# Spreading the last two experts one by one, and moving the spread of a pair behind the gathers

### What does this kernel compute?

```python
for gi in range(N_EXPERT_GROUPS):
    hdn = (jax.nn.silu(jnp.einsum('nd,edf->nef', xt, w_gate[gi]))
           * jnp.einsum('nd,edf->nef', xt, w_up[gi]))
    hdn = hdn * comb[:, gi, :, None].astype(hdn.dtype)
    y = y + jnp.einsum('nef,efd->nd', hdn, w_down[gi])
...
out = rmsnorm(h, norm_final_w)
return out[:, N_META:]
```

### Which lines change?

A spread of an earlier pair is made behind the second piece of the gather, ahead of the down product, instead of between gate and up. Experts 30 and 31 are no longer a pair: each gets its own share matrix, built twice side by side so that it fills 128 rows after the transpose, and its result stays as the down product left it, with the two column halves in two halves of the partitions (one copy of 128x512). Each is spread by products with K=64: expert 30's first two between up 31 and the transposes of the middle of 31, its other two behind those transposes, and expert 31's four behind the last down product.

```diff
-YS = 2 * EXPERTS - 1
+YS = 2 * EXPERTS - 2
+GIVES = PAIRS + 1
+ALONE = (EXPERTS - 2, EXPERTS - 1)
...
-        share = xgT[:, 0, 0, :]
+        shares = xgT[:, 0, 0, :], xgT[:, 0, 1, :]
+        yalone = ysb[:, 0:512], ysb[:, 512:D]
...
+                    if e in ALONE:
+                        nc.scalar.activation(yalone[g], pb[7], ACT.Copy).then_inc(S("ysb"), 1)
+                    else:
+                        for half in range(2):
...
+                def weights(a, b, turned_before):
+
+                    if again or a:
+                        dve.wait_ge(S("givep"), turned_before)
+                    for t in range(TT):
+                        for f, e in enumerate((a, b)):
+                            ins = V.tensor_scalar(hotw[:, t, f, :], iota_c[:], plan[:, e, t:t + 1], plan[:, e, TT + t:TT + t + 1], ALU.is_equal, ALU.mult)
+                    ins.then_inc(S("hotw"), 1)
...
+                    if e == EXPERTS - 1:
+                        weights(e, e, GIVES * ps + PAIRS)
...
                     if g == 0:
...
+                        weights(e, e if e in ALONE else e + 1, GIVES * ps + i)
...
+                    if e in ALONE:
+                        dve.wait_ge(S("givep"), GIVES * ps + PAIRS + g)
+                        V.tensor_copy(shares[g], pb[6][:, FF // 2:FF // 2 + TT * P]).then_inc(S("give"), 1)
...
-                dve.wait_ge(S("y"), experts + EXPERTS)
-                V.tensor_copy(ysb[SLOTS:2 * SLOTS, 512:1024], pb[7][SLOTS:2 * SLOTS, :]).then_inc(S("ysb_side"), 1)
...
-                def spread_last():
-
-                    pe.wait_ge(S("give"), pairs + PAIRS)
-                    pe.wait_ge(S("ysb"), YS * (ps + 1))
-                    for t in range(TT):
-                        for half in range(2):
-                            if half == 1:
-                                pe.wait_ge(S("ysb_side"), 1 * ps + 1)
-                            ins = T.matmul(pb[2 * t + half], share[:, t * P:(t + 1) * P], ysb[:, half * 512:(half + 1) * 512],
-                                           start=False, stop=True, skip_group_check=True)
+                def spread_alone(g, t):
+
+                    pe.wait_ge(S("give"), GIVES * ps + PAIRS + g)
+                    pe.wait_ge(S("ysb"), YS * (ps + 1) - 1 + g)
+                    for half in range(2):
+                        rows = slice(half * SLOTS, (half + 1) * SLOTS)
+                        ins = T.matmul(pb[2 * t + half], shares[g][rows, t * P:(t + 1) * P], yalone[g][rows],
+                                       start=False, stop=True, skip_group_check=True)
+                        if g:
                             ins.then_inc(S("closed"), 1)
...
-                    if g == 1:
+                    if g == 1 or e in ALONE:
...
-                    if g == 0 and i:
-                        spread(i - 1)
                     gate_up(e, 1, "up")
...
                         gather(q + 1, j, 0)
+                    if e == EXPERTS - 1:
+                        spread_alone(0, 0)
                     turn_mid(e)
+                    if e == EXPERTS - 1:
+                        spread_alone(0, 1)
                     if q + 1 < QUADS:
                         gather(q + 1, j, 1)
+                    if g == 0 and i:
+                        spread(i - 1)
                     down(e)
...
-                spread_last()
+                for t in range(TT):
+                    spread_alone(1, t)
```

More of the change, by code:

```diff
@@ L1066, in one_pass @@
                             act.wait_ge(S("closed"), 4 * ps)
-                    for half in range(1 if last else 2):
-                        nc.scalar.activation(ysb[g * SLOTS:(g + 1) * SLOTS, half * 512:(half + 1) * 512],
-                                             pb[7][half * 64:half * 64 + SLOTS, :], ACT.Copy).then_inc(S("ysb"), 1)
+                    if e in ALONE:
+                        nc.scalar.activation(yalone[g], pb[7], ACT.Copy).then_inc(S("ysb"), 1)
+                    else:
+                        for half in range(2):
+                            nc.scalar.activation(ysb[g * SLOTS:(g + 1) * SLOTS, half * 512:(half + 1) * 512],
+                                                 pb[7][half * 64:half * 64 + SLOTS, :], ACT.Copy).then_inc(S("ysb"), 1)
                     if g == 1 and not last:
                         act.wait_ge(S("ysb"), YS * ps + 2 * e + 2)
-                        act.wait_ge(S("give"), PAIRS * ps + (pair + 1))
+                        act.wait_ge(S("give"), GIVES * ps + (pair + 1))
                         for half in range(2):
@@ L1675, in one_pass @@
                     if g == 0:
-                        if again or i:
-                            dve.wait_ge(S("givep"), pairs + i)
-                        for t in range(TT):
-                            for f in range(2):
-                                ins = V.tensor_scalar(hotw[:, t, f, :], iota_c[:], plan[:, e + f, t:t + 1], plan[:, e + f, TT + t:TT + t + 1], ALU.is_equal, ALU.mult)
-                        ins.then_inc(S("hotw"), 1)
+                        weights(e, e if e in ALONE else e + 1, GIVES * ps + i)
                     if q + 1 < QUADS:
                         bring(q + 1, j)
-                    if g == 1:
-                        dve.wait_ge(S("givep"), pairs + (i + 1))
+                    if e in ALONE:
+                        dve.wait_ge(S("givep"), GIVES * ps + PAIRS + g)
+                        V.tensor_copy(shares[g], pb[6][:, FF // 2:FF // 2 + TT * P]).then_inc(S("give"), 1)
+                    elif g == 1:
+                        dve.wait_ge(S("givep"), GIVES * ps + (i + 1))
                         if again or i:
@@ L1691, in one_pass @@
                             dve.wait_ge(S("closed"), 4 * ps)
[L1692 to L1697, removed]
+                        V.tensor_reduce(wslot[:, 0:1], pb[6][:, FF // 2:FF // 2 + TT * P], AX.X, ALU.add).then_inc(S("wslot"), 1)
+                        V.tensor_scalar(give[:], pb[6][:, FF // 2:FF // 2 + TT * P], 0.0, None, ALU.is_gt).then_inc(S("give"), 1)
+                        dve.wait_ge(S("wslot"), (PAIRS - 1) * ps + (i + 1))
                     if e == LOOK and not again:
                         counted.append(fullest(dve))
-                dve.wait_ge(S("y"), experts + EXPERTS)
-                V.tensor_copy(ysb[SLOTS:2 * SLOTS, 512:1024], pb[7][SLOTS:2 * SLOTS, :]).then_inc(S("ysb_side"), 1)
             def finish(over):
@@ L2106, in gate_up @@
                             pe.wait_ge(S("hT"), experts + e)
-                        elif g == 0:
-                            pe.wait_ge(S("give"), pairs + i)
+                        elif g == 0 or e in ALONE:
+                            pe.wait_ge(S("give"), GIVES * ps + i + (e == EXPERTS - 1))
                     w = ring[:, RING_AT[3 * (e % RINGS) + c], :].rearrange("p (k q h j) -> p k h q j", k=KT, h=2, j=2)
@@ L2122, in spread @@
                 def spread(i):
-                    pe.wait_ge(S("give"), pairs + (i + 1))
+                    pe.wait_ge(S("give"), GIVES * ps + (i + 1))
                     for half in range(2):
@@ L2151, in turn_mid @@
                     ins.then_inc(S("hTp"), 1)
-                    if g == 1:
-                        pe.wait_ge(S("hotw"), pairs + (i + 1))
+                    if g == 1 or e in ALONE:
+                        pe.wait_ge(S("hotw"), GIVES * ps + i + 1 + (e == EXPERTS - 1))
                         for t in range(TT):
@@ L2163, in down @@
                     if again or e:
-                        pe.wait_ge(S("ysb"), YS * ps + 2 * e)
-                    if again and e == 0:
-                        pe.wait_ge(S("ysb_side"), 1 * ps)
+                        pe.wait_ge(S("ysb"), YS * ps + 2 * e - (e == EXPERTS - 1))
                     if e < EXPERTS - 1:
```

### What did one profiled run look like?

One profiled execution on the slowest core, in us unless ns is written; L12 is line 12 of the kernel. 1 busy time (PEld: TensorE's weight loads), 2 busy tenths in 40 slices (PEclk: granted clock), 3 DMA queues, 4 the chain that ended last, 5 costly groups with the idle time before them and its releaser, 6 DMA issues.

```text
span 788.8 us, 16077 instructions
## 1 busy us (share of the span) xinstructions
PE 760.5 (96%) x6517; PEld 540.1 (68%) x6517; DVE 324.7 (41%) x794; ACT 312.8 (40%) x632; POOL 125.0 (16%) x208
## 2 busy tenths in 40 slices
PE   8999999999999999899999999999999999999895
PEld 8989989998998998755555555555555555455352
DVE  4792778589575855722111211211221111111112
ACT  6974688596575654612212121212112121121123
POOL 7463142224532550000000000000000000000000
PEclk9997999999999999999999999999999999999998
DMA  8453655655655336999999999999999999999992
GB/s 209 136 131 78 159 130 135 162 147 135 152 144 149 108 108 235 428 425 430 425 427 428 426 428 429 427 425 426 428 427 426 428 426 427 428 429 425 428 409 99
DMA packets 80240, 241.06 MB, mean 306 GB/s; under 512 B 6817, under 2 KB 65298, under 8 KB 67874
## 3 DMA queue, kind: packets, MB, share of 16 engines
q1 hardware_dynamic: 79858, 239.19, 79.5%
q10 hardware_dynamic: 304, 0.79, 0.4%
HBM read 238.92 MB, written 1.05 MB: 304 GB/s over the span
## 4 chain that ended last, share of the span: by engine, by line
PE 78%; DMA 10%; issue 5%; DVE 3%; POOL 1%; ACT 1%; DVEq 0%; POOLq 0%; ACTq 0%
PE banks L2118 23%; PE banks L1774 20%; PE banks L2174 12%; DMA ring<-in_expert_w_up_dram 10%; PE banks L2051 3%; PE banks L2129 3%; PE banks L1969 2%; PE banks L1893 1%; PE banks L1906 1%; PE banks L2150 1%; PE banks L1954 1%; PE banks L1910 1%; PE banks L1897 1%; PE banks L1931 1%; PE banks L1915 1%
## 5 line engine op out<-in xcount | busy, mean ns | idle before, releaser
L2118 PE MATMUL banks<-ring,bench 128*64 128x256 f32 x2048 | 242.5, 389 | 7.6 <-DMA ring<-in_expert_w_up_dram 4.0
L2118 PEld LDWEIGHTS banks<-ring,bench 128*64 128x64 f32 x2048 | 145.1, 134 | 110.9 <-issue 28.9
L1774 PE MATMUL banks<-rounded 128*128 128x256 f32 (+3 forms) x1344 | 201.2, 296 | 2.4 <-DVE desk L1428 1.4
L1774 PEld LDWEIGHTS banks<-rounded 128*128 128x128 f32 (+1 forms) x1344 | 173.1, 190 | 6.5 <-issue 1.6
L1673 DVE TENSOR_TENSOR bench<-banks,bench 128x256 f32<-128x256 f32 x32 | 13.6, 425 | 265.7 <-PE banks L2118 150.8
L2174 PE MATMUL banks<-ring,bench 128*64 128x512 f32 x512 | 116.9, 598 | 1.5 <-ACT bench L1057 1.5
L1068 ACT ACTIVATE ysb<-banks 64x512 f32<-64x512 f32 x63 | 37.2, 591 | 121.4 <-PE banks L2174 120.7
L1057 ACT ACTIVATE bench<-banks 128x256 f32<-128x256 f32 x32 | 12.3, 384 | 176.4 <-PE banks L2150 176.4
L836 ACT ACTIVATE rounded<-room 128x1024 fp32r<-128x1024 f32 x64 | 67.4, 1054 | 22.4 <-PE banks L1774 15.0
L2174 PEld LDWEIGHTS banks<-ring,bench 128*64 128x64 f32 x512 | 33.9, 136 | 61.9 <-issue 54.8
L1292 DVE TENSOR_TENSOR rounded<-room,rounded 128x1024 fp32r<-128x1024 f32 x49 | 65.9, 1345 | 15.4 <-ACT rounded L836 14.3
(11 more groups left out here) (288 smaller groups left out, 865.9 us busy)
## 6 DMA issues: line engine op xcount, KB each, us to landing
ring<-in_expert_w_gate_dram SPq DMA_DIRECT2D x31, 2048.0 KB, 28.5
ring<-in_expert_w_up_dram SPq DMA_DIRECT2D x30, 2048.0 KB, 28.6
ring<-in_expert_w_down_dram SPq DMA_DIRECT2D x30, 2048.0 KB, 28.3
room<-in_w_in_dram SPq DMA_DIRECT2D x56, 512.0 KB, 4.1
ring<-in_expert_w_down_dram SPq DMA_DIRECT2D x8, 512.0 KB, 17.9
room<-in_w_out_dram SPq DMA_DIRECT2D x8, 512.0 KB, 3.5
ring<-in_expert_w_gate_dram SPq DMA_DIRECT2D x4, 512.0 KB, 7.2
ring<-in_expert_w_up_dram SPq DMA_DIRECT2D x4, 512.0 KB, 6.8
```

The lines of the kernel that those rows point to most:

```text
L1774: ins = T.matmul(o, a, b[:, k, lo_at:L], start=(k == 0 and n == 0), stop=(k == KT - 1 and n == 2))
L2118: ins = T.matmul(pb[5 + c][half * 64:half * 64 + SLOTS, 0:256], xgT[:, q % ROOMS, kt, j * SLOTS:(j + 1) * SLOTS], w[:, kt, half], start=(k ...
```

### How long did it take before?

| what | value |
| --- | --- |
| time, median of 3 runs | 785.81 us (784.26 to 790.49) |
| the profiled execution: time, span | 790.57 us, 788.8 us |
| TensorE busy, share of the span | 760.5 us, 96% |
| VectorE, ScalarE busy | 324.7 us (41%), 312.8 us (40%) |
| traffic in each 19.7 us slice of the last 60% of the span, but the last two | 425 to 430 GB/s |
| gate 30, first product to the start of down 30 | 749.50 to 760.65 us |
| gate 31 and up 31 | 764.40 to 771.87 us |
| last down, last spread | 773.36 us, 777.79 us |
| the four squares of the final norm | 778.93 to 782.19 us |

### Did it help?

Run time stayed within half a per cent, up by 0.4%.

The changed kernel takes 790.26 us in the median of 22 runs (786.86 to 793.49), the kernel before 786.55 us in the runs beside them (784.26 to 791.68). The ratio is 1.004 with a 95% interval of 1.0022 to 1.0058, which is 1.7 to 4.6 us slower. Of the kernel before, 15 of the 22 runs lie at 784.26 to 787.73 us (median 785.81) and 7 at 790.22 to 791.68 us (790.57); of the changed kernel 11 lie at 786.86 to 789.06 us (787.92) and 11 at 791.47 to 793.49 us (792.72). That is 2.1 to 2.2 us more in either group; the medians of all runs lie 3.7 us apart because the changed kernel's falls between its groups.

A forecast was written before the change was run, and what follows sets the result against it. Near its end the kernel was taken as bound by the stream of expert weights, then a TensorE tail. The terms 1.55 + 0.4 + 0.65 - 0.2 gave 2.4 us slower: 788.2 us, between 785.0 and 791.0.

The forecast's parts named there:

- The moved spread leaves a wait for a load and lands in front of down 30: At expert 30: up 30 starts about 0.9 us earlier, the 1.95 us spread delays down 30 by 1.55 us, to 762.2.
- Gate 31 and up 31 follow it at once, their loads having landed: After down 30: gate 31 and up 31 start without waiting for loads, so the 1.55 us delay enters the sum whole.
- The turn of 31: Expert 30's K=64 pairs overfill idles of about 0.57 and 0.25 us, adding 0.4 and 0.65 us before down 31.
- Halving the last spread gives almost nothing back, since ScalarE's squares set the pace: At the end: the last spread shrinks by 1.83 us, but squares of about 0.85 us each leave only 0.2 us gained.
- The rival way to a faster kernel: Up 30 landed by 753.4, moved spread free, squares following halved products: end 1.5 us earlier; faster by over 1% given 0.01.
- first term: Down 30 starting 1.55 us later, at 762.2 instead of 760.65, behind the moved spread and expert 30's weight transposes.

### Why was the prediction right?

The change made the kernel slower, by 0.4% in the first set of runs (1.7 to 4.6 us) and by 0.23% in a second set (0.2 us faster to 3.8 us slower). The main cause is shown: expert 30's four K=64 products stand at the turn of expert 31, in front of the last down product, and do not fit into TensorE's idle time there. From the start of gate 31 to the issue of the last store the kernel before took 20.17 and 20.16 us in two profiles, the changed kernel 21.17 us in both. With those products put behind the last down product, and nothing else changed, it was 20.12 us. With only the spread of earlier pairs put back it stayed at 21.23 us. Over all eight profiles it was 20.12 to 20.17 us in the five without those products at the turn, and 21.17 to 21.23 us in the three with them. This is 1.0 us of the loss.

The second cost is down 30. It comes 1.24 to 1.36 us later, counted from gate 30, because the moved spread and the transposes of expert 30's own weights now stand in front of it. Only 0.35 to 0.7 us of that reaches gate 31: it starts 0.45 and 0.8 us behind the landing of its load, where the kernel before starts 0.1 us behind. The two costs make 1.4 to 1.7 us from the landing of gate 31's load to the last store.

A third cost, 0.2 to 0.5 us, lies outside the traced span: the time of a run exceeds its span by 1.7 us in the kernel before and by 2.0 to 2.2 us in every version that spreads experts 30 and 31 one by one (medians). The prediction has no term for it, and its cause is not shown.

- **The moved spread leaves a wait for a load and lands in front of down 30: right in kind.** The prediction said 1.55 us later; 1.24 and 1.36 us were measured. Moved alone in the kernel before, the spread cost 0.33 us there; expert 30's transposes alone, with the spread left between gate and up, cost 0.35 us. Together they cost more than the sum, because each alone hides in the same 0.47 us that TensorE waits for ScalarE's copy. (The spread's 1.95 us is 1.98 us by the rows of before, 753.34 to 755.32.)
- **"Gate 31 and up 31 follow it at once, their loads having landed": the step that was mis-sized.** In the kernel before, gate 31 itself starts as its load lands. From the start of down 30 to that of gate 31 the changed kernel takes 3.48 us in both profiles, the kernel before 3.75 and 4.49 us, so it waits 0.27 and 1.01 us there. A delay of down 30 first uses up that wait, so 0.35 to 0.7 us and not 1.55 us went on to the end. In the version with expert 30's products behind the last down product, which keeps the late down 30, the load landed late and gate 31 started 0.1 us behind it: there this cost was nothing.
- **The turn of 31: right.** Expert 30's two pairs of products were said to overfill the two idle stretches around the transposes by 0.4 and 0.65 us, 1.05 us in sum. Gate 31 to down 31 went from 8.96 to 10.06 us, 1.1 us more.
- **Halving the last spread gives almost nothing back, since ScalarE's squares set the pace: right.** The K=64 products do run two at a time: eight records in 1.99 us, where eight K=128 records took 3.67 us. The Trainium skill, "TensorE: Matmul & The Clock Gate", section "The mechanism", says that products in different row groups of the array overlap; these rows agree. But the first square still waits 1.13 us from the first product (1.14 before), and the squares pace the rest: from the first square to the last store it was 5.64 us and is now 5.54 us. The prediction said 0.2 us, the gain was 0.1 us. (The prediction took 0.85 us for a square; 0.17 us of that was a wait for TensorE, and without it the second square now follows the first at 0.78 us.) The Trainium skill, "TensorEngine Tiling (Array Packing)", section "PSUM Bottleneck", warns that tiling speeds up TensorE but not the emptying of the banks, which is what these numbers show.
- **The rival way to a faster kernel did not occur.** By it the move costs nothing if up 30's load has landed when gate 30 ends, and the squares follow the halved products. Up 30 waited 1.02 us for its load, and the squares did not follow.

Gains of the move in earlier pairs came to nothing. While TensorE was behind the weight stream, a pair took 26.71 us instead of 27.14 us, but TensorE only caught up with the stream earlier, at 600 us instead of 632 us, and waited for its loads from there.

The three costs add up to 1.6 to 2.2 us, against 2.4 us in the prediction's sum, whose first term was too large and which lacked the third cost. The whole way from gate 0 to the issue of the last store agrees: 452.07 us (332.50 to 784.57) and 452.85 us (332.03 to 784.88) before, 454.25 us (331.97 to 786.22) and 454.22 us (325.94 to 780.16) after, which is 1.4 to 2.2 us more without the third cost. The times agree too, if the runs are compared within the two groups into which those of either kernel fall: 2.1 and 2.2 us more in the first set, 1.1 and 2.0 us in the second. The 3.7 us between the medians of the first set and the ratios' 1.8 and 3.1 us also hold the shares of the two groups, and that they lie around the forecast 2.4 us is in part luck. The ratios of the four versions with parts of the change, 0.9989 to 1.0000 with intervals of about 0.27% to either side, cannot tell costs of 0.3 to 1 us apart; the distances in the traces do.

### What carries over to other kernels?

Where loads arrive one by one, count a delay from the landing of the next load: what lies in front of a wait for a load is free up to the length of that wait, and what is saved there is given back. Work moved into an idle stretch must be compared with that stretch in its own place, and an idle stretch hides only one of two edits that both aim at it. Before a product in a tail is made shorter, look whether the engine that reads its result is already the pace of the tail.

### What did the runs show of the hardware?

The landing of equal loads wanders between executions. From the landing of gate 30's load to that of gate 31's, three loads of 2 MB, it took 14.9 us in one profile of the kernel before (709.33 + 40.1 to 724.00 + 40.3) and 15.6 us in the other (708.92 + 40.1 to 723.58 + 41.0).

TensorE's granted clock differed in the first 100 us between executions of one and the same kernel, with the engine equally busy. The view by windows (window, us, busy time of PE, PEld, DVE, ACT and POOL with counts, granted clock, DMA share, GB/s) of the changed kernel, first profile, span 790.8 us:

```profile
50.00:75.00 25.00, 23.62 (x248) 21.84 (x248) 12.21 (x29) 12.08 (x27) 12.36 (x17) 0.73 0.44 107
```

then its second profile, span 784.3 us:

```profile
50.00:75.00 25.00, 23.61 (x319) 21.37 (x321) 15.42 (x36) 16.66 (x38) 12.36 (x17) 1.00 0.56 149
```

A mean of 0.73 means that the clock stood at its lower level, 1.2 GHz instead of 2.4, for a good half of these 25 us. Before it fell TensorE was as busy in one execution as in the other: for all of the time from 25 to 50 us and for 2.6 of the 4 us from 52 to 56 us, at a clock of 1.00 in both. From 58 to 72 us it was busy all the time in both, and the clock was 0.57 in the first profile and 1.00 in the second. Fewer matmuls were done from 50 to 75 us (248 against 319), and gate 0 starts 6.0 us later (331.97 against 325.94). Both profiles of the kernel before have the drop too (0.73), but it has executions of either kind: its runs in the second set that took up to 788.5 us have a mean granted clock of 0.993 to 0.999 over the span, those of 790.1 us and more 0.988 to 0.990. What brings the drop on was not tried.
